# Moving the second modulation group of an RG-LRU block from the input projection to just ahead of the output projection, with the output projection column by column

### Which function is being tuned?

```python
cs = jax.nn.silu(c)
mod = cs @ mod_w[l] + mod_b[l]                       # (1,1024) @ (1024,6144)
sh_m, sc_m, g_m = mod[:, :D], mod[:, D:2 * D], mod[:, 2 * D:3 * D]
sh_f, sc_f, g_f = mod[:, 3 * D:4 * D], mod[:, 4 * D:5 * D], mod[:, 5 * D:]
h = modulate(rmsnorm(x, norm_mix[l]), sh_m, sc_m)
mix = rglru_mixer(h, ...)
x = x + g_m[:, None, :] * mix
h = modulate(rmsnorm(x, norm_ffn[l]), sh_f, sc_f)
x = x + g_f[:, None, :] * swiglu(h, w_gate[l], w_up[l], w_down[l])

def rglru_mixer(h, w_in, conv_w, conv_b, w_gates, b_gates, lru_lambda, w_out):
    u = h @ w_in                                     # (256,1024) @ (1024,2560)
    y_br = jax.nn.gelu(u[..., :LRU_WIDTH])
    x_br = u[..., LRU_WIDTH:]
    ...                                              # causal convolution over 4 tokens
    g = jnp.einsum('bshi,hio->bsho', xb, w_gates)    # 5 heads of 256
    ...                                              # sigmoids, decay a, input b
    _, hs = lax.associative_scan(_lru_combine, (a, b), axis=1)
    return (hs.astype(h.dtype) * y_br) @ w_out       # (256,1280) @ (1280,1024)
```

### Which lines change?

Group 1 leaves the x columns of the input projection. It now stands after the last y column, with group 2 behind it (group 2 in a PSUM bank of its own, B[4] in place of B[6]), and its rows are turned into columns halfway through group 2. The output projection becomes the common `residual` helper: one column after the other, the first waiting for each z block in turn. On ScalarE the copy of group 1's rows moves behind the square roots, and the transfer of the late constants moves there too, from the feed-forward stage. On VectorE the bias of group 1 is added after the last z block.

```diff
@@ TensorE
     def mod_group(i):
         first, n = GROUPS[i]
+        bank = B[4] if i == 2 else B[6]
         for k in range(KD):
             for j in range(4):
                 w = feed.tile("mods", k, first + n * j, n)
-                out, lhsT = B[6][32 * j:32 * j + 32, 0:n * P], m.silu32[:, 32 * k:32 * k + 32]
+                out, lhsT = bank[32 * j:32 * j + 32, 0:n * P], m.silu32[:, 32 * k:32 * k + 32]
...
-    rows = mod_group(1)
     for n in range(KL):
...
         lru_column(KL + n, B[n % 4][:, 0:T])
-        steps(rows, n < KD)
-    rows_to_columns(1)
     for hh in range(LRU_HEADS):
...
-    steps(mod_group(2), KD)
-    for n in range(4):
+    rows, more = mod_group(1), mod_group(2)
+    steps(rows, KD)
+    e.wait_ge(s.col_out, COL_OUT["lru_y"] + KL)
+    steps(more, KD // 2)
+    rows_to_columns(1)
+    steps(more, KD // 2)
+
+    def lru_free(n):
         if n < 2:
             e.wait_ge(s.gate_r, 2 * LRU_HEADS - 1 + n)
-        else:
+        elif n < 4:
             e.wait_ge(s.gate_i, 2 * LRU_HEADS - 3 + n)
-    for k in range(KL):
-        e.wait_ge(s.lru_z, k + 1)
-        for n in range(4):
-            w, z = feed.tile("lru_w_out", k, n), m.ig[:, k * T:(k + 1) * T]
-            if k < KL - 1:
-                fed(B[n][:, 0:T], w, z, k == 0, False)
-            else:
-                mm(B[n][:, 0:T], w, z, False, True).then_inc(s.res, 1)
-    rows_to_columns(2)
-    for n in range(4, KD):
-        e.wait_ge(s.xT, 8 * NORM_FFN0 + n - 3)
-        for k in range(KL):
-            w, z = feed.tile("lru_w_out", k, n), m.ig[:, k * T:(k + 1) * T]
-            if k < KL - 1:
-                fed(B[n - 4][:, 0:T], w, z, k == 0, False)
-            else:
-                mm(B[n - 4][:, 0:T], w, z, False, True).then_inc(s.res, 1)
-        for done in range(0 if n == 4 else n - 1, n):
-            e.wait_ge(s.square, squares_before(NORM_FFN0) + done + 1)
-            sum_of_squares(NORM_FFN0, done)
-    e.wait_ge(s.square, squares_before(NORM_FFN0) + KD)
-    sum_of_squares(NORM_FFN0, KD - 1)
+        if n == 2:
+            rows_to_columns(2)
+    residual("lru_w_out", KL, lambda k: m.ig[:, k * T:(k + 1) * T], NORM_FFN0, lambda k: e.wait_ge(s.lru_z, k + 1), lru_free)
@@ ScalarE
-    mod_rows(1)
     for hh in range(LRU_HEADS):
...
         act(m.rg[:, o], m.rg[:, o], ACT.Sqrt, scale=0.25).then_inc(s.mult, 1)
-    mod_rows(2)
+    e.dma_start(m.pk[:, EARLY_COLS:NCOLS], dram["packed"][:, EARLY_COLS:NCOLS]).then_inc(s.late, 16)
+    for i in range(1, GROUPS_FIRST):
+        mod_rows(i)
     squares(NORM_FFN0)
...
-            if (layer, f) == (0, 2):
-                e.dma_start(m.pk[:, EARLY_COLS:NCOLS], dram["packed"][:, EARLY_COLS:NCOLS]).then_inc(s.late, 16)
@@ VectorE
-    mod_columns(1)
...
+    mod_columns(1)
     e.wait_ge(s.mod, 2)
-    residual(m.mods(0, 2), lambda n: mod_columns(2) if n == 4 else None)
+    residual(m.mods(0, 2), lambda n: mod_columns(2) if n == 2 else None)
```

More of the change, by code:

```diff
@@ L52 @@
 PER_VECTOR = KD * KD // TPC
+GROUPS_FIRST = 3
 MODS = len(GROUPS) + len(VECTORS)
@@ L1205, in mod_rows @@
         n = GROUPS[i][1] * P
-        act(m.mod_rows[:, 0:n], B[6][:, 0:n], ACT.Copy).then_inc(s.mod_row, 1)
+        act(m.mod_rows[:, 0:n], (B[4] if i == 2 else B[6])[:, 0:n], ACT.Copy).then_inc(s.mod_row, 1)
     def root(norm):
```

### Where does the old version spend its time?

How to read it: one execution, slowest core, us unless ns; L and a number is a source line. 1 busy time by engine, 2 the same in 40 slices (tenths; PEclk the granted TensorE clock), 3 DMA queues, 4 the chain that set the end, 5 groups by cost and what they waited for, 6 DMA issues and landing times.

```text
span 1860.1 us, 25549 instructions
## 1 busy us (share of the span) xinstructions
PE 1572.3 (85%) x11252; PEld 1162.5 (62%) x11252; DVE 545.5 (29%) x1193; ACT 261.4 (14%) x623; POOL 71.6 (4%) x96
## 2 busy tenths in 40 slices
PE   7999999998879999999868878998976666677666
PEld 4777888885647888878656656786843223233223
DVE  3463444202122211024656563423320000000002
ACT  2242000002221000001322122231010000000001
POOL 0030000000000000000010110300000000000000
PEclk9999999998879999999989999999987778777777
DMA  9753877644343644434200000332759999999992
GB/s 400 267 203 130 329 296 297 257 150 159 116 166 127 233 151 156 139 113 158 69 24 24 2 24 26 112 113 89 296 202 421 421 421 421 418 421 414 421 420 114
DMA packets 57486, 405.41 MB, mean 218 GB/s; under 512 B 6168, under 2 KB 8344, under 8 KB 8864
## 3 DMA queue, kind: packets, MB, share of 16 engines
q1 hardware_dynamic: 53984, 390.35, 53.6%
q10 hardware_dynamic: 3392, 13.42, 1.9%
HBM read 402.69 MB, written 1.06 MB: 217 GB/s over the span
## 4 chain that ended last, share of the span: by engine, by line
PE 67%; DMA 21%; DVE 9%; ACT 2%; issue 1%; POOL 0%; ACTq 0%; SPq 0%; DVEq 0%
PE bank L409 65%; DMA weight_ring<-weights 21%; DVE arena L1562 3%; PE bank L416 2%; DVE arena L1568 2%; ACT arena L1199 1%; DVE arena L1565 1%; DVE arena L1893 1%; DVE rstd L1618 0%; DMA arena<-x 0%; DVE rstd L1960 0%; DVE arena L1755 0%; DVE arena L1891 0%; ACT L1199 0%; POOL arena L2192 0%
## 5 line engine op out<-in xcount | busy, mean ns | idle before, releaser
L409 PE MATMUL bank<-normed_T,weight_ring 128*128 128x256 f32 x2640 | 608.2, 387 | 27.1 <-ACT arena L1199 12.4
L409 PEld LDWEIGHTS bank<-normed_T,weight_ring 128*128 128x128 f32 x2640 | 501.6, 193 | 114.4 <-ACT arena L1199 22.3
L409 PE MATMUL bank<-weight_ring,arena 128*32 128x256 f32 (+1 forms) x2976 | 269.6, 486 | 130.3 <-DMA weight_ring<-weights 122.3
L409 PE MATMUL bank<-arena,weight_ring 128*128 128x256 f32 x1456 | 330.2, 384 | 12.8 <-ACT arena L1199 6.8
L409 PEld LDWEIGHTS bank<-arena,weight_ring 128*128 128x128 f32 x1456 | 278.8, 193 | 54.0 <-issue 11.3
L409 PEld LDWEIGHTS bank<-weight_ring,arena 128*32 128x32 f32 (+1 forms) x2976 | 101.7, 132 | 282.3 <-DMA weight_ring<-weights 184.1
L1199 ACT ACTIVATE arena<-bank 128x256 f32<-128x256 f32 (+4 forms) x299 | 109.9, 374 | 1148.3 <-PE bank L409 759.7
L409 PE MATMUL bank<-arena 64*64 64x64 f32 (+7 forms) x3184 | 226.5, 279 | 24.9 <-DVE arena L1562 11.7
L409 PEld LDWEIGHTS bank<-arena 64*64 64x64 f32 (+5 forms) x3184 | 179.2, 158 | 86.1 <-issue 40.2
L1568 DVE SCALAR_TENSOR_TENSOR arena<-arena,bank 128x256 f32<-128x256 f32 x141 | 59.4, 421 | 539.8 <-PE bank L409 278.8
L416 PE MATMUL bank<-packed_consts,arena 128*128 128x128 f32 (+1 forms) x166 | 42.1, 353 | 61.5 <-DVE arena L1565 27.8
(11 more groups left out here) (123 smaller groups left out, 643.0 us busy)
## 6 DMA issues: line engine op xcount, KB each, us to landing
weight_ring<-weights SPq DMA_DIRECT2D x370, 1024.0 KB, 9.5
arena<-ahead ACTq DMA_DIRECT2D x8, 1024.0 KB, 18.2
packed_consts<-packed ACTq DMA_DIRECT2D x1, 2852.0 KB, 11.5
arena<-bias_by_distance ACTq DMA_DIRECT2D x2, 1024.0 KB, 6.9
arena<-x SPq DMA_DIRECT2D x1, 1024.0 KB, 5.3
out<-arena SPq DMA_DIRECT2D x2, 512.0 KB, 2.6
packed_consts<-packed SPq DMA_DIRECT2D x1, 254.5 KB, 2.8
bias_by_distance<-arena ACTq DMA_DIRECT2D x1, 16.0 KB
```

What stands on the lines that cost most here:

```text
L409: return e.matmul(out, lhsT, rhs, start=start, stop=stop, skip_group_check=True)
```

### How fast was the old version?

| what | value |
|---|---|
| median of 3 runs | 1860.44 us (1859.38 to 1861.89) |
| the profiled execution: time, span | 1861.89 us, 1860.1 us |
| mean granted TensorE clock | 0.91 |
| TensorE busy | 1572.3 us, 85% of the span |
| VectorE busy | 545.5 us, 29% |
| ScalarE busy | 261.4 us, 14% |
| GpSimd busy | 71.6 us, 4% |
| ring chunks: 370 transfers of 1024 KB | median 9.5 us from issue to landing |
| late constants: 1 transfer of 2852 KB, issued by ScalarE in the feed-forward stage | 11.5 us from issue to landing |
| chain that ended last | TensorE 67%, DMA 21%, VectorE 9% |

### What was predicted before the run?

TensorE was taken to bound the stage but for one hole; the output projection would begin 143.4 - 135.05 = 8.4 us later, with nothing behind it giving that back, so 1868.8 us, range 1863 to 1874.

### Did it help?

Run time went up by 0.80%.

The kernel became slower: 1875.74 us as the median of 4 runs (1872.17 to 1877.0) against 1860.21 (also 4 runs), a ratio of 1.0080 with a 95% interval of 1.0061 to 1.0097. The forecast was 1868.8 us, so the direction held and the size did not: 15.5 us were lost, 8.4 were forecast.

A forecast was written before the change was run, and what follows sets the result against it.

The forecast's parts named there:

- The move frees about 11.2 us before the y columns end: Input projection: without group 1 in the x columns, the last y column ends about 11.2 us sooner, near 117.1.
- The ring is full there and can't run ahead, so the missing chunks come at 2.5 us each: Behind the last y column: seven of 12 group chunks are missing and come about 4 + 6 x 2.5 = 19 us later.
- The last z block, VectorE's input to the output projection, no longer matters: Output projection start: the last z block comes near 138, before the start near 143, so waiting for z costs nothing more.
- The constants' transfer adds its own 6.8 us and costs that only because the ring starves: Behind the last y column: the late constants' 2852 KB, issued amid the group chunks, add 6.8 us at the DMA rate.
- The output projection starts 26 us after the y columns: Output projection: it begins near 117.1 + 26 = 143, where before it began at 135.05.
- The first missing chunk: Behind the last y column: the first group chunk not resident in the ring, put at about 4 us after it.
- the sum: Start of the output projection: 143.4 - 135.05 = 8.4 us later than before, taken as the kernel's whole loss.
- If the ring's chunks went ahead of the constants, the time would be 1858 us: Strongest way to the other side: chunks reach TensorE by 19 us, groups fill the hole, about 1858 us; faster given 0.09.
- The output projection's 80 tiles take as long as before, as the clock falls as far or further: Output projection: its 80 tiles take unchanged time, the clock having fallen to 0.85 before and now as far or further.
- Nothing behind it gives it back: After the output projection: the 8.4 us stay lost, since the feed-forward stage that loses the constants' transfer was TensorE's.

### Why the forecast had the direction and missed the size

The main cause, shown: TensorE starved for weights. The change makes it want 12 chunks of 1 MB of modulation weights in one go behind the last y column. Five and a half lay in the ring of six slots; the others came at the rate of DMA, 421 to 429 GB/s, and the late constants' 2852 KB had to share that rate. TensorE sat idle for 14.5 us there, and the output projection began 30.1 us after the y columns, where it had begun 6.8 us after them (128.25 to 135.05). Two runs show it. When group 1's matmuls were left in place but took their operand from SBUF, so that its 8 chunks were not loaded, the output projection's first tiles began 11.2 us after the y columns and the kernel took 1861.27 us against 1861.41: the whole loss of 15.5 us was gone. When only the constants' transfer was put back in its old place, the kernel took 1865.54 us: two thirds of the loss were gone.

The forecast went, step by step:

- *The move frees about 11.2 us before the y columns end.* Right. The last y column ended at 116.8 to 117.0 us against 128.25 in executions with a fast start, and at 120.2 to 120.7 against 132.0 in those with a slow one: 11.2 to 11.8 us.
- *The ring is full there and can't run ahead, so the missing chunks come at 2.5 us each.* Right. With the constants' transfer put back in its old place, chunks came 2.5 us apart.
- *The last z block, VectorE's input to the output projection, no longer matters.* Right in the changed kernel: the last z block was written at 141.7 us and the last group chunk came at 149.8.
- *The constants' transfer adds its own 6.8 us and costs that only because the ring starves.* The second half is shown: moved in the kernel before, where the ring had chunks in hand, it cost nothing (ratio 1.0002, 0.9993 to 1.0011). As to the first half, with the output projection's old order it delayed the start of that projection by 28.2 - 21.4 = 6.8 us, and with the new order by 29.9 - 21.7 = 8.2 us, taking the mean of the two executions. The timed runs have it otherwise: about 10 us under the new order (1875.7 against 1865.5, ratios 1.0080 and 1.0027) and about 3 under the old one (ratios 1.0053 and 1.0035).
- *The output projection starts 26 us after the y columns.* This is the term that was mis-sized: 30.1 us. The first missing chunk was put at 4 us and came at 5.9 to 6.0; the last part of group 2 itself, left out of the sum, takes 0.6 to 1.0 us; and in the changed kernel the last chunk came 1.1 to 1.3 us later than at the 2.5 us spacing. Two slips in the sum are small beside this: 117.1 + 26 is 143.1 and not 143.4, and 2852 KB at 421 GB/s are 6.9 us and not 6.8.
- *If the ring's chunks went ahead of the constants, the time would be 1858 us.* Not borne out by the two nearest runs. With the constants out of the way the output projection began 21.7 us after the y columns, not 19, and the kernel took 1865.5 us. With group 1 not loaded the ring did not starve at all, the first column ended with the last z block as this step had it, and the kernel still took 1861.3 us.
- *The output projection's 80 tiles take as long as before, as the clock falls as far or further.* Right in this pair of executions, 40.3 us against 40.7, and both are slow: with the old order (the first four columns together) behind the same starving ring they took 37.7 us. In the changed kernel the first 4.2 us ran at a granted clock of 0.50, the lower of the two levels of 1.2 and 2.4 GHz, after 23.8 us in which TensorE had been busy for 9.3; over the first 20 us the clock stood at 0.87. In the kernel before it stood at 0.85 over the first 20 us, after a hole of 3.1 us. So the loss was there before the change too, and the step held because it was there twice; how much of it an execution has is partly luck, as the kernel before with only the constants moved took 39.4 us.
- *Nothing behind it gives it back.* Right. At the end of the output projection the changed kernel was 15.4 us behind, of which the slow start of its execution is 3.7, so 11.7 us. Against the kernel before with only the constants moved, whose execution had the same slow start, it was 12.9 us behind. At the end of the span it was 13.0 us behind the kernel before.

With 30.1 us in place of 26 and 11.4 us freed, the sum gives 30.1 - 11.4 - 6.8 = 11.9 us, and the traces show 11.7 to 12.9. That explains about half of what the forecast missed. The timed medians lie 15.5 us apart, and the last 3 us or so are in no term of the sum; the two profiled executions lie only 13.0 us apart, so the traces can't place them.

The Trainium skill's page "DMA: Bandwidth & Descriptors", section "Queues, rings and completion order", has each DMA engine round-robin between the queues that have work, packet by packet. The trace agrees: from 125 to 139 us the ring's queue moved 3.07 MB and the constants' queue 2.92 MB, at 428 GB/s together. The constants took 13.5 us to land; one ring chunk was first used in the midst of that (129.95 us), and the next came 8.5 us behind it in place of 2.5. Nothing gave the urgent chunks precedence.

The same skill's page "TensorE: Matmul & The Clock Gate", section "HAM oscillation — how this bites in real kernels", describes waits for DMA that let TensorE's clock fall, so that the next burst starts slow. The trace agrees with it here: 0.62 while it waited for the chunks and 0.50 as the output projection began.

Why nothing was won by filling the hole: even with group 1's loads left out the kernel was not faster than before (ratio 0.9999, 0.9989 to 1.0008). The move takes 11 us of group work from ahead of the y columns, and the hole that it is to fill was only 3.1 us. The rest must be hidden behind z blocks, and the column-by-column projection makes room for it by waiting: its first column can't end before the last z block, 21.1 us after the y columns, where the kernel before had by then been at its first four columns for 14 us. So with this order of the projection a draw was the most that the move could give, as far as the runs show, and the loads took it 15 us below. Whether the old order with the loads left out would have won something was not tried.

What stays open. The move of group 1 alone, with the constants' transfer and the old order put back, was timed at 1.0035 (1.0022 to 1.0047), about 6 us, while its trace shows the output projection ending only 0.2 to 1.5 us later than in the two traces with the old place of group 1, once starts are alike; the profiled execution was the fastest of its five, and where the others lost more can't be seen. Nor is it settled why the old order gave back 5 us beside the constants' transfer and nothing without it. In both executions of the changed kernel that were profiled, the last group chunk came more than 1 us late and the clock then stood at half; in the one with the old order neither was so. A late chunk is not what the low clock needs: with the constants put back and the new order kept, the last chunk came on time (2.5 us behind its forerunner), and the last 8 records of group 2 took 1.00 us all the same (0.64 at full clock), with a granted clock of 0.71 over the next 4.4 us. And in all three of these executions the clock was already low at those last records, before the first instruction whose place the order changes, so the 5 us can't simply be put down to the order.

### What carries over to other kernels?

Matmuls that fill a hole on TensorE fill it only if their weights are already on chip: count the chunks that the stretch wants at once, take off what the ring holds, and price the rest at the DMA rate, here 2.5 us a chunk against 1.0 us of matmul. The first chunk of such a run comes later than its rate says, here after 6 us. Weight-heavy and work-light matmuls belong spread among work-heavy ones, where the kernel before had group 1 at no wait; a full ring with DMA at 136 to 154 GB/s ahead of the stretch is a sign that DMA's time was thrown away earlier. A bulk transfer was free here beside a ring with chunks in hand, and beside one that starved it delayed what came next by its full length, 6.8 us, or more.

### What did the runs show of the hardware?

Executions of the same instructions differ by 3.2 to 3.9 us by the end of the y columns, and the difference arises in their first 40 us. In some the granted clock was 0.50 from 26.4 to 31.8 us; there the kernels with group 1 moved had their last y column done at 120.2 to 120.7 us. In others it was 1.00 from 26.4 us on, and they had it done at 116.8 to 117.0. The kernel before showed 128.25 with the fast start and, with only a later transfer moved, 132.0 with the slow one. Both profiled executions of the changed kernel had the slow start and the profiled one of the kernel before had not, so about 3.7 us of the difference of those two traces at this point must not be put down to the change.

The first missing chunk was used 5.9 to 6.0 us after the last y column in all five executions in which group 1 was loaded there, though DMA's rate makes 2.5 us of a chunk; the start of such a run costs more than its rate.
